# Expert rows through DRAM by indirect DMA in place of one-hot matmuls, in a two-layer hybrid trunk with a top-2-of-8 expert mixer

### What is the reference?

```python
def swiglu(h, w_gate, w_up, w_down):
    return (jax.nn.silu(h @ w_gate) * (h @ w_up)) @ w_down

def moe_swiglu(h, router_w, w_gate, w_up, w_down):
    ...
    logits = (h @ router_w).astype(jnp.float32)
    top_val, top_idx = lax.top_k(logits, TOP_K)          # TOP_K = 2
    wts = jax.nn.softmax(top_val, axis=-1)
    gate = jnp.sum(jax.nn.one_hot(top_idx, N_EXPERTS, dtype=jnp.float32) * wts[..., None], axis=-2)

    def run(args):
        xc, gc = args
        a = jnp.einsum('nd,edf->nef', xc, w_gate)        # w_gate, w_up: (8, 1024, 3584)
        u = jnp.einsum('nd,edf->nef', xc, w_up)
        hid = jax.nn.silu(a) * u * gc[..., None].astype(xc.dtype)
        return jnp.einsum('nef,efd->nd', hid, w_down)    # w_down: (8, 3584, 1024)
    ...

# in reference(), layer 1
        h = h + moe_swiglu(hn, router_w[j], moe_w_gate[j], moe_w_up[j], moe_w_down[j])
    return rmsnorm(h, final_norm_g)
```

### What was edited?

Rows of experts 1 to 7 no longer come from a matmul. VectorE works out, for each token and each of its two choices, a row number expert x 128 + place, with a number out of bounds for a row that has no place in this pass. GpSimd writes the rows of `hn` with four indirect DMAs to the DRAM tensor `x_sent`, which was filled with zeros during layer 0's channel mixer. SyncE loads one expert's 128 rows at a time into `x_rows` (512 KB), among the weight loads, and TensorE transposes them. On the way back GpSimd stores `y_e` of experts 0 to 6 to the DRAM tensor `y_sent` (512 KB each), and in the last expert four indirect DMAs gather each token's two rows into `y_back`, which VectorE weighs and adds to `h` during that expert. Expert 0's rows are still gathered by matmul, and expert 7's output is still scattered by matmul. So the transposes that make `spread_e` are 2 in place of 16. `expert_units`, the loops and the counts of the semaphores are adapted to this; ScalarE's and TensorE's code for some experts now stands outside the loop.

```diff
+        x_sent = nc.dram_tensor("x_sent", (EXPERTS * P, D), F32, kind="Internal").ap()
+        y_sent = nc.dram_tensor("y_sent", ((EXPERTS - 1) * P, D), F32, kind="Internal").ap()
...
# SyncE, expert_units
+                    if j == 4 and not last:
+                        sp.wait_ge(x_stored, 64 * (half + 1))
+                        sp.wait_ge(gather_done, i + (EXPERTS * half + 1))
+                        sp.dma_start(x_rows[:, :], x_sent[bass.ds(i * P + P, P), :]).then_inc(x_rows_landed, 16)
...
# GpSimd
+                    pool.wait_ge(h_mixed, 2)
+                    nc.gpsimd.memset(nought[:, :], 0.0).then_inc(nought_ready, 1)
+                    pool.wait_ge(nought_ready, 1)
+                    for e in range(EXPERTS):
+                        pool.dma_start(x_sent[e * P:(e + 1) * P, :], nought[:, :]).then_inc(x_cleared, 16)
+                    pool.wait_ge(x_cleared, 16 * EXPERTS)
...
-                nc.gpsimd.tensor_copy(spread_e[:, :], spread[:, 0, :]).then_inc(spread_e_ready, 1)
-                with pool.Fori(1, EXPERTS) as i:
-                    pool.wait_ge(scatter_done, i + EXPERTS * half)
-                    nc.gpsimd.tensor_copy(spread_e[:, :], spread[:, i, :]).then_inc(spread_e_ready, 1)
...
+                for t in range(TT):
+                    for n in range(2):
+                        pool.indirect_dma_start(out=x_sent, out_offset=bass.IndirectOffsetOnAxis(to_slot[:, n, t:t + 1], 0),
+                                                in_=hn[:, t, :], in_offset=None, bounds_check=EXPERTS * P - 1, oob_is_err=False).then_inc(x_stored, 16)
+                nc.gpsimd.memset(y_back[:, :, :, :], 0.0).then_inc(y_back_zero, 1)
+                with pool.Fori(0, EXPERTS - 1) as i:
+                    pool.wait_ge(y_e_ready, i + (EXPERTS * half + 1))
+                    pool.dma_start(y_sent[bass.ds(i * P, P), :], y_e[:, :]).then_inc(y_stored, 16)
+                pool.wait_ge(y_back_zero, half + 1)
+                pool.wait_ge(y_stored, 16 * (EXPERTS - 1) * (half + 1))
+                for t in range(TT):
+                    for n in range(2):
+                        pool.indirect_dma_start(out=y_back[:, t, n, :], out_offset=None, in_=y_sent,
+                                                in_offset=bass.IndirectOffsetOnAxis(to_slot[:, n, t:t + 1], 0),
+                                                bounds_check=(EXPERTS - 1) * P - 1, oob_is_err=False).then_inc(y_back_landed, 16)
...
# VectorE
+                for n in range(2):
+                    last = V.tensor_tensor(prod[:, n, :, :], hit[:, n, :, :], place[:, :, :], ALU.mult)
+                step(last)
+                step(V.tensor_reduce(slot[:, :, :], prod[:, :, :, :], AX_X, ALU.add))
...
+                V.tensor_copy(to_slot[:, :, :], off[:, :, :]).then_inc(slots_ready, 1)
...
+                def combine(t, n):
+
+                    hh = h[:, t, :]
+                    if n:
+                        dve.wait_ge(h_combined, 4 * half + 2 * t + 1)
+                    V.scalar_tensor_tensor(out=hh, in0=y_back[:, t, n, :], scalar=ex[:, t, 1 - n:2 - n], in1=hh,
+                                           op0=ALU.mult, op1=ALU.add).then_inc(h_combined, 1)
...
-                        if j == 1 and not first:
-                            add(i, e0 - 1)
+                        if last and j in (3, 4, 5, 6):
+                            if j == 3:
+                                dve.wait_ge(y_back_landed, 64 * (half + 1))
+                            combine((j - 3) // 2, (j - 3) % 2)
...
# TensorE
+                def rows_T(i):
+
+                    pe.wait_ge(x_rows_landed, i * 16 + 16 * ((EXPERTS - 1) * half + 1))
+                    for k in range(KC):
+                        last = M.transpose(psum[:, 5 + k // 4, (k % 4) * P:(k % 4 + 1) * P], x_rows[:, k * P:(k + 1) * P], ident[:, :])
+                    last.then_inc(gather_done, 1)
...
-                        if j == 1 and not first:
-                            scatter(i, e0 - 1)
-                        if j == STEPS - 2:
-                            gather(i + 1)
+                        if j == STEPS - 2 and not last_one:
+                            rows_T(i)
                         if j:
                             down(i, j - 1, base + 6 * j + 4, n - 1)
-                        if j == 1 and not first:
-                            pe.wait_ge(h_added, i + e0)
```

More of the change, by code:

```diff
@@ L34 @@
 CMP_M = (T - 32) // 16 + 1
-SPREAD_BANKS = (2, 3, 4, 7)
 CMP_C = 32 * HD // P
@@ L133, in hybrid_trunk @@
             f_lo = mb("f_lo", [P, 2, 2, T], F32R)
+            nought = mb("nought", [P, D])
         with ExitStack() as own:
@@ L136, in mb @@
                 return own.enter_context(nc.sbuf_tensor(name, shape, dt))
-            pick = mb("pick", [P, EXPERTS + 1, TT, P])
-            spread = mb("spread", [P, EXPERTS, T])
+            pick = mb("pick", [P, 2, TT, P])
             spread_e = mb("spread_e", [P, T])
+            x_rows = mb("x_rows", [P, D])
+            y_back = mb("y_back", [P, TT, 2, D])
+            prod = mb("prod", [P, 2, TT, EXPERTS])
+            slot = mb("slot", [P, 2, TT])
+            off = mb("off", [P, 2, TT])
+            off_low = mb("off_low", [P, 2, TT])
+            to_slot = mb("to_slot", [P, 2, TT], I32)
             sel_hi = mb("sel_hi", [P, KC, P], F32R)
@@ L147, in hybrid_trunk @@
             xTf = mb("xTf", [P, KC, T])
-            gated = mb("gated", [P, EXPERTS, TT, P])
+            gated = mb("gated", [P, TT, P])
             slot_no = mb("slot_no", [P, P])
@@ L205, in hybrid_trunk @@
             sem("xTf_ready"), sem("lg_done"), sem("dv_ready"), sem("ex_ready"), sem("chosen_ready"), sem("pos_done"), sem("most_ready"))
-        pick_ready, gated_ready, spreadT_done, spread_ready, spread_e_ready = (
-            sem("pick_ready"), sem("gated_ready"), sem("spreadT_done"), sem("spread_ready"), sem("spread_e_ready"))
+        pick_ready, gated_ready, spreadT_done, spread_e_ready = (
+            sem("pick_ready"), sem("gated_ready"), sem("spreadT_done"), sem("spread_e_ready"))
+        nought_ready, x_cleared = sem("nought_ready"), sem("x_cleared")
+        slots_ready, x_stored, x_rows_landed, y_stored, y_back_zero, y_back_landed, h_combined = (
+            sem("slots_ready"), sem("x_stored"), sem("x_rows_landed"), sem("y_stored"), sem("y_back_zero"), sem("y_back_landed"), sem("h_combined"))
         gather_done, sel_hi_ready, sel_ready = sem("gather_done"), sem("sel_hi_ready"), sem("sel_ready")
@@ L317, in _, with expert_units @@
             mixer_units(1, MIX1_U)
-            def expert_units(base, i, first):
-                eg, eu = (w[0, i if first else bass.ds(i, 1)].rearrange("(k p) n -> p k n" if first else "a (k p) n -> p (a k) n", p=P)
+            def expert_units(base, i, half, last=False):
+                first = isinstance(i, int) and i == 0
+                eg, eu = (w[0, bass.ds(i, 1)].rearrange("a (k p) n -> p (a k) n", p=P)
                           for w in (moe_w_gate, moe_w_up))
                 def down(e, j, u, k):
-                    for half in range(2):
-                        r = 512 * j + 256 * half
+                    for hf in range(2):
+                        r = 512 * j + 256 * hf
                         src = moe_w_down[0, bass.ds(e, 1), r:r + 256, :].rearrange("a (k p) n -> p (a k) n", p=P)
-                        load_unit(sp, u + half, src, k, PER_EXPERT)
+                        load_unit(sp, u + hf, src, k, PER_EXPERT)
                 for j in range(STEPS):
@@ L331, in expert_units @@
                     for n, w in enumerate((eg, eu)):
-                        for half in range(2):
-                            load_unit(sp, base + 6 * j + shift + 2 * n + half,
-                                      w[:, 4 * half:4 * half + 4, 512 * j:512 * j + 512], i, PER_EXPERT)
+                        for hf in range(2):
+                            load_unit(sp, base + 6 * j + shift + 2 * n + hf,
+                                      w[:, 4 * hf:4 * hf + 4, 512 * j:512 * j + 512], i, PER_EXPERT)
                     if j:
@@ L338, in expert_units, with expert_stream @@
                         down(i - 1, STEPS - 1, base + 4, i)
[L340 to L346, removed]
+                    if j == 4 and not last:
+                        sp.wait_ge(x_stored, 64 * (half + 1))
+                        sp.wait_ge(gather_done, i + (EXPERTS * half + 1))
+                        sp.dma_start(x_rows[:, :], x_sent[bass.ds(i * P + P, P), :]).then_inc(x_rows_landed, 16)
+            def expert_stream(half, start):
+                expert_units(start - 2, 0, half)
+                with sp.Fori(1, EXPERTS - 1) as i:
+                    expert_units(start - 2, i, half)
+                expert_units(start - 2, EXPERTS - 1, half, True)
+                for hf in range(2):
+                    r = 512 * (STEPS - 1) + 256 * hf
+                    load_unit(sp, start + MOE_UNITS - 2 + hf,
```

(129 more changed lines are left out.)

### Where does the old version spend its time?

One profiled execution on the slowest core, in us unless ns is written; L12 is line 12 of the kernel. 1 busy time (PEld: TensorE's weight loads), 2 busy tenths in 40 slices (PEclk: granted clock), 3 DMA queues, 4 the chain that ended last, 5 costly groups with the idle time before them and its releaser, 6 DMA issues.

```text
span 1673.3 us, 22881 instructions
## 1 busy us (share of the span) xinstructions
PE 1622.7 (97%) x8834; PEld 1374.1 (82%) x8834; DVE 1197.1 (72%) x833; ACT 1025.5 (61%) x813; POOL 74.5 (4%) x83
## 2 busy tenths in 40 slices
PE   7999999999999999999999999999999999999996
PEld 6979889998888977887887887887887787787784
DVE  4644755454463666888878888888878878878885
ACT  4636543344464645766766767767667667667664
POOL 2100300000010120000000000000000000000000
PEclk9999999999999999999999999999999999999998
DMA  9652446555754355999999999999999999999991
GB/s 337 200 197 101 140 151 200 177 157 178 249 160 150 112 172 190 365 344 346 354 338 347 355 335 357 346 333 357 347 342 348 350 338 350 348 349 339 350 365 52
DMA packets 217869, 457.05 MB, mean 273 GB/s; under 512 B 7225, under 2 KB 60497, under 8 KB 217809
## 3 DMA queue, kind: packets, MB, share of 16 engines
q1 hardware_dynamic: 214400, 443.94, 74.3%
q0 software_dynamic: 3408, 12.29, 2.2%
HBM read 455.14 MB, written 1.05 MB: 273 GB/s over the span
## 4 chain that ended last, share of the span: by engine, by line
PE 90%; DVE 4%; ACT 2%; DMA 1%; issue 1%; POOL 1%; DVEq 0%; SPq 0%; ACTq 0%
PE psum L253 27%; PE psum L255 26%; PE psum L254 26%; DVE w_lo L243 2%; PE psum L1452 2%; PE psum L1225 2%; PE psum L1472 2%; PE psum L1521 1%; DMA raw<-in_w_in 1%; ACT w_hi L236 1%; POOL gates L437 1%; DVE hn L767 1%; ACT y_e L696 0%; PE psum L1271 0%; ACT eT_hi L719 0%
## 5 line engine op out<-in xcount | busy, mean ns | idle before, releaser
L243 DVE TENSOR_TENSOR w_lo<-raw,w_hi 128x2048 fp32r<-128x2048 f32 (+1 forms) x424 | 964.5, 2283 | 281.8 <-ACT w_hi L236 281.4
L236 ACT ACTIVATE w_hi<-raw 128x2048 fp32r<-128x2048 f32 (+1 forms) x424 | 806.9, 1905 | 325.2 <-PE psum L255 315.8
L253 PE MATMUL psum<-w_hi,sel_hi 128*128 128x512 f32 x896 | 358.7, 400 | 9.6 <-DVE w_lo L243 7.2
L255 PE MATMUL psum<-w_hi,sel_lo 128*128 128x512 f32 x896 | 351.2, 392 | 0.0
L254 PE MATMUL psum<-w_lo,sel_hi 128*128 128x512 f32 x896 | 349.0, 389 | 0.0
L253 PE MATMUL psum<-xT_hi,w_hi 128*128 128x256 f32 (+1 forms) x800 | 230.3, 288 | 9.5 <-DVE xT_lo L775 8.0
L254 PE MATMUL psum<-xT_lo,w_hi 128*128 128x256 f32 (+1 forms) x800 | 227.9, 285 | 0.0
L255 PE MATMUL psum<-xT_hi,w_lo 128*128 128x256 f32 (+1 forms) x800 | 227.8, 285 | 0.0
L253 PEld LDWEIGHTS psum<-w_hi,sel_hi 128*128 128x128 f32 x896 | 168.4, 188 | 48.0 <-DVE w_lo L243 13.2
L255 PEld LDWEIGHTS psum<-w_hi,sel_lo 128*128 128x128 f32 x896 | 168.2, 188 | 38.6
L254 PEld LDWEIGHTS psum<-w_lo,sel_hi 128*128 128x128 f32 x896 | 168.4, 188 | 34.6
(11 more groups left out here) (263 smaller groups left out, 1440.1 us busy)
## 6 DMA issues: line engine op xcount, KB each, us to landing
raw<-in_moe_w_gate SPq DMA_DIRECT2D x112, 1024.0 KB, 5.2
raw<-in_moe_w_up SPq DMA_DIRECT2D x112, 1024.0 KB, 5.5
raw<-in_moe_w_down SPq DMA_DIRECT2D x112, 1024.0 KB, 5.7
raw<-in_w_in SPq DMA_DIRECT2D x36, 1024.0 KB, 6.4
raw<-in_ffn_w_gate SPq DMA_DIRECT2D x10, 1024.0 KB, 5.5
raw<-in_ffn_w_up SPq DMA_DIRECT2D x10, 1024.0 KB, 5.6
raw<-in_ffn_w_down SPq DMA_DIRECT2D x10, 1024.0 KB, 4.9
gates<-in_cmp_w POOLq DMA_DIRECT2D x4, 2048.0 KB, 10.3
```

What stands on the lines that cost most here:

```text
L236: nc.scalar.activation(w_hi[0:parts, u % SPLIT, 0:n], raw[0:parts, u % RAW, 0:n], ACT.Copy).then_inc(hi_ready, 1)
L243: nc.vector.tensor_tensor(w_lo[0:parts, u % SPLIT, 0:n], raw[0:parts, u % RAW, 0:n], w_hi[0:parts, u % SPLIT, 0:n].bitcast(F32), ALU.subtr ...
L253: nc.tensor.matmul(o, lhs[0], rhs[0], start=start, stop=False)
L255: return nc.tensor.matmul(o, lhs[1], rhs[0], start=False, stop=stop)
```

### What were the times without the change?

| what | before |
|---|---|
| device time, median of 3 runs | 1677.07 us |
| lowest to highest run | 1672.07 to 1679.08 us |
| span of the profiled execution | 1673.3 us |
| PE busy | 1622.7 us (97%) |
| DVE busy | 1197.1 us (72%) |
| ACT busy | 1025.5 us (61%) |
| POOL busy | 74.5 us (4%) |
| moved by DMA | 457.05 MB, mean 273 GB/s |
| HBM written | 1.05 MB |
| expert weights | 3 x 112 loads of 1024 KB |
| expert stage, first expert matmul to last scatter, by the chain of waits | 637.95 to 1659.97 us |
| chain that ended last, by engine | PE 90%, DVE 4%, ACT 2%, DMA 1% |

### Did it help?

The edit saved 3.0% of the run time.

| what | before | after |
|---|---|---|
| device time, median | 1677.70 us, 4 runs (1672.07 to 1679.08) | 1628.26 us, 4 runs (1624.31 to 1629.30) |
| span of the profiled execution | 1673.3 us | 1622.6 us |
| first expert matmul to the end of the last scatter | 637.95 to 1659.97: 1022.0 us | 634.90 to 1609.11: 974.2 us |
| one expert, from a point of one expert to the same point of the next, mean of six | 127.18 us | 121.07 us |
| PE busy | 1622.7 us (97%) | 1570.6 us (97%) |

The ratio after to before is 0.9704, with a 95% interval from 0.9684 to 0.9724: the kernel is 3.0% faster, 49.4 us between the medians. 47.8 us of the 50.7 us between the two spans lie in the expert stage.

A forecast was written before the change was run, and what follows sets the result against it. The prediction took TensorE to bound the kernel in the expert stage. From 1677 us it took off 44 us of TensorE work and added 6 us of waits for weights, giving 1639 us, range 1629 to 1655 us.

The forecast's parts named there:

- That TensorE bounds the stage and what leaves its order of work leaves the time: Expert stage: TensorE is busy 118.96 of 120 us, so work removed from it shortens the end, if weights can follow.
- 24.0 us for seven scatters: Expert stage, TensorE: seven of eight scatters go, at 3.43 us each, saving 24.0 us.
- 18.8 us for seven gathers against transposes: Expert stage, TensorE: eight transposes replace a 3.57 us gather, saving 2.69 us for each of seven experts, 18.8 us.
- 1.5 us for the spread transposes: TensorE: sixteen spread transposes cost 1.75 us, two would cost about 0.2, so 1.5 us are saved.
- Seven gathers: Expert stage: the number of gathers the prediction counted as replaced by transposes, saving 2.69 us each.
- 6 us of waits of TensorE for weights: Expert stage: with DMA having 3% to spare, a few TensorE waits for weights add about 6 us in all.
- The rival, slower at 341 GB/s with several queues: Expert stage: DMA moves only 341 GB/s, weights and rows take 1065 us, kernel about 1720 us; chance of slower 0.05.
- What was counted as nothing: Row numbers, indirect stores, zeros and final gather have tens of us before they are needed; VectorE and GpSimd savings: 0 us.

### Why was the prediction wrong, and what held?

The forecast was 1639 us with a range from 1629 to 1655; the kernel took 1628.26 us, 0.7 us below the range and 10.7 us below the forecast. The direction and the mechanism held; two terms of the sum were mis-sized: 6 us were added for waits of TensorE for weights, which did not come, and a ninth gather, worth 3.5 us, was not counted among what leaves.

**Main cause of the gain.** The expert stage is bounded by TensorE's own order of work, before and after, and the change takes matmuls out of it. With four matmuls of a scatter's shape put back into experts 1 to 7, and nothing else, the stage grew by 24.0 us and the kernel took 1651.27 us. With the one-hot gathers put back alone the stage grew by 18.7 us and the kernel took 1647.37 us. The kernel before also gathered once more than it has experts; with that ninth gather alone taken out of it, its stage shrank by 3.5 us. The 14 fewer transposes for `spread_e` shorten the first step by 1.6 us (637.95 to 651.92 us before, 634.90 to 647.27 us after), which is read from the two traces and was not tested by itself. Together that is 47.8 us, and the expert stage takes 1022.0 us before and 974.2 us after, 47.8 us less.

**That TensorE bounds the stage and what leaves its order of work leaves the time: right.** It was read from 118.96 busy us in 120, with a granted clock of 1.00, the upper level, 2.4 GHz. The changed kernel still has 118.94 of 120.

**24.0 us for seven scatters, 18.8 us for seven gathers against transposes, 1.5 us for the spread transposes, by durations in the chain: right.** 24.0, 18.7 and 1.6 us were measured. What makes the one-hot products dear is float32: a scatter's four matmuls of 512 columns take 3.43 us, 0.86 us each, and a float32r matmul of the same shape in the same chain takes 0.23 us. The Trainium skill, "FP8 and Floating Point Precision", section "TensorE Precision Notes", has true FP32 as four passes through the array; the trace comes near that, with 3.7 times a float32r matmul. A float32 transpose of 128 columns takes 0.11 us, against 0.22 us for a gather's float32 matmul of 128 columns (3.57 us for 16).

**Seven gathers: a count that was one short.** The sum had seven gathers that become transposes, and nothing for an eighth that goes altogether. The kernel before ran nine, 288 matmul rows at 32 each, the ninth for an expert that doesn't exist, and the changed kernel dropped it when the last expert's code moved out of the loop. It was worth 3.5 us, as its removal alone showed: the kernel before took 1672.90 us without it, against 1676.41 with it.

**6 us of waits of TensorE for weights: wrong, there are none.** This step took 383 GB/s as what a saturated queue moves, from two short stretches of 394 and 372 GB/s, and so found 3% to spare at the 371 needed. The 6 us did not follow even from that, since by its own numbers DMA needed 117.7 us of an expert's 121.6. The changed kernel moves 373 GB/s, and TensorE waits 7.3 us for `w_lo` between 660 and 1600 us, where the kernel before has 7.2 us from 700 us to its end. With 2.1 MB more an expert it moved 388 and an expert still took 121.1 us; with 6.3 MB more it came to its limit, 397 GB/s, and an expert took 129.5 us. So 6% were to spare. The 383 was low because it came from two stretches. From 1100 to 1225 us the kernel before has eleven stretches of 5 us with a DMA share of 1.03 or more; they moved 372 to 403 GB/s, 392 in the mean. Four of them (length, busy us of PE, PE loads, DVE, ACT and POOL, granted clock, DMA share, GB/s):

```profile
1130.00:1135.00 5.00, 5.00 (x23) 4.13 (x22) 4.55 (x3) 4.00 (x3) 0.00 (x0) 1.00 1.04 397
...
1170.00:1175.00 5.00, 5.00 (x19) 3.30 (x18) 5.00 (x7) 0.81 (x1) 0.99 (x1) 1.00 1.03 372
...
1190.00:1195.00 5.00, 5.00 (x26) 4.13 (x25) 4.59 (x4) 3.10 (x2) 0.00 (x0) 1.00 1.03 398
...
1205.00:1210.00 5.00, 5.00 (x24) 4.10 (x23) 4.60 (x3) 3.83 (x4) 0.00 (x0) 1.00 1.04 403
```

The Trainium skill, "DMA: Bandwidth & Descriptors", section "Specifications", gives about 358 GB/s as the HBM limit of a core. By that figure the changed kernel's expert stage would be bounded by DMA at 126 us an expert, an estimate from that page for 45.1 MB; the measured 397 GB/s decide against it here. In its section "Bandwidth" the same page says that this share holds with both cores of an HBM domain streaming, and this program runs on one.

**The rival, slower at 341 GB/s with several queues: did not come.** With stores of `y_e` and loads of `x_rows` among the weights DMA moved 373 GB/s, and 397 with 6.3 MB more an expert. The stretch from 5 to 15 us, from which 341 was read, has another mix of transfers (1742 of its 2172 packets are under 2 KB, and GpSimd's queue has half of the packet time), and it did not foretell the expert stage.

**What was counted as nothing: right.** The routing arithmetic ends with `to_slot` at 636.5 us, the four indirect stores start between 637.6 and 643.4 us, and `x_rows` is first loaded at 694.9 us and transposed at 726.5 us. The four indirect gathers start between 1505.5 and 1512.1 us and land 8.8 us after their issue, in the median; the first of the adds that use them runs at 1544.8 us. The zeros are written in layer 0 from 223.6 us on; the kernel after is 0.25 us behind the kernel before ahead of them (an add to `h` at 215.56 and 215.31 us) and 0.34 us at the end of that channel mixer (411.35 and 411.01 us). The end of the kernel behind the last scatter takes 13.3 us before and 13.5 us after.

The sum with the measured terms, from the median that the forecast started from: 1677.1 - 24.0 - 18.7 - 1.6 - 3.5 + 0 = 1629.3 us, for 1628.26 measured. The two missed terms, 6 us of waits and 3.5 us for the ninth gather, err the same way and make up 9.5 of the 10.7 us; what is left is less than the 5.0 us between the lowest and the highest of the four runs.

### What carries over to other kernels?

Where one engine is busy 99% of a stretch, as TensorE was here, the durations of what leaves its order of work can be summed, and here they came out to a fraction of a us. But take the counts from the trace too (rows divided by rows of one), since a loop may do once more than the algorithm needs. Small work in float32 that TensorE does between float32r products, here one-hot gathers and scatters at 3.4 to 3.6 us each, was worth handing to DMA, since DMA had the bandwidth left and the rows were ready tens of us ahead. How much bandwidth is left is not to be read from two short stretches: the mean over all stretches with a full DMA share came to 392 GB/s, and an added load of known size showed the limit, 397.

### What did the runs show of the hardware beyond that?

The granted clock falls for a few us in two places ahead of the expert stage, and not in every execution. The first is in the matmuls from 591 us on. TensorE had been busy 2.41 us of the 5 us before in the kernel before, and 2.69 us in the kernel after. The second is in the routing part, in and behind its small float32 matmuls. Both in the kernel before, and then in the kernel after (length, busy us of PE, PE loads, DVE, ACT and POOL, granted clock, DMA share, GB/s):

```profile
590.00:595.00 5.00, 4.00 (x12) 3.15 (x13) 5.00 (x5) 1.26 (x2) 3.77 (x3) 0.71 0.01 3
...
625.00:630.00 5.00, 5.00 (x25) 5.00 (x25) 2.37 (x17) 0.20 (x1) 0.00 (x0) 0.50 0.54 210
```

```profile
590.00:595.00 5.00, 3.68 (x16) 3.06 (x17) 4.82 (x5) 1.41 (x3) 3.77 (x3) 1.00 0.03 11
...
625.00:630.00 5.00, 4.75 (x29) 4.75 (x30) 1.35 (x6) 0.00 (x0) 0.00 (x0) 0.70 0.50 198
```

1.00 is 2.4 GHz, and 0.50 is 1.2 GHz for the whole stretch. In the first place eight matmuls in a row of the kernel before take 0.42 to 0.43 us each where the same ones take 0.23 us in the kernel after, which is 1.6 us. The second place, from an add to `h` (at 613.57 us before and 612.28 us after) to the first expert matmul, takes 24.4 us in the kernel before and in the changed kernel with the gathers put back, with four more and with twelve more loads an expert, all four with 0.50 from 625 to 630 us. It takes 22.6 us in the changed kernel (0.70), and 22.7 us in the changed kernel with four matmuls put back and in the kernel before without its ninth gather (both 0.82). Both times occur with the change and without it, so the 1.8 us between them go with the clock and not with the change. The same holds of the first place: from 590 to 595 us the kernel before without its ninth gather has 1.00, and the changed kernel with four more loads an expert has 0.67. The two places, less 0.3 us that the kernel after was behind at 591 us, are the 3.05 us by which its expert stage began earlier (634.90 against 637.95 us). So of the 50.7 us between the two profiled spans these 3.05 us go with the granted clock and are not the change's. The mean granted clocks of the four runs of the changed kernel point the same way: 0.992 in the fastest, 1624.31 us, and 0.989, 0.989 and 0.988 in the others, 1627.48 to 1629.30 us. What decides when the clock falls was not looked into.

Not tried: the gathers through DRAM alone, with all scatters kept, and the change with the VectorE adds of the scatters put back; the parts add up to the whole without them.
